# Two-layer hybrid block with eight routed experts: the smallest expert in halves, the router ahead of the modulation, another final norm

### What is the reference?

```python
x = x + mx[2] * (ox @ w_out[layer])
tokens = modulate(rms_norm(x, norm2_g[layer]), mx[3], mx[4])   # norm * gain * (1 + scale) + shift
logits = (tokens @ router_w).astype(jnp.float32)               # 256 x 8
top_logit, top_idx = lax.top_k(logits, 2)
gate = jax.nn.softmax(top_logit, axis=-1)
...
hid = jax.nn.silu(xb @ w_gate[e]) * (xb @ w_up[e])             # 1024 -> 3584
y = hid @ w_down[e]                                            # 3584 -> 1024
...
x = x + mx[5] * y                                              # y: sum of gate * expert rows
return rms_norm(x, final_g)
```

### What does the change do?

An order of nine static items replaces eight: the one-group item 7 is run in two parts, chunks 0 and 1 before item 6 and chunks 2 and 3 after it. Each part gathers its tokens, scatters and adds its own share of the output. The ring's positions run on across the parts (24 and 18 pieces). The gather of a next item is issued only where a static next item exists; spilled items gather for themselves.

The logits are formed from `xT` before the norm: the router's weights are multiplied by `modv[1][:, 32:40]` (the scale with the gain), the product with `xT` is packed four blocks at a time into 32-row strips and folded, then multiplied by each token's inverse root and added to the router's product with the shift. The row turns follow the choice of experts and are issued in two halves.

The addition of an item's rows goes straight into `xT`, multiplied by `modv[1][:, 40+k]`, in place of `yacc`. The final norm is taken on rows: `xT` is turned, ScalarE squares with a sum along the row, and VectorE scales by the inverse root and a gain that was loaded to all partitions.

```diff
+WHOLE = (0, 1, 2, 3)
+PLAN = ((0, WHOLE), (1, WHOLE), (2, WHOLE), (3, WHOLE), (4, WHOLE), (5, WHOLE), (7, (0, 1)), (6, WHOLE), (7, (2, 3)))
+STATIC = len(PLAN)
...
+            def raw_logits():
+                pe.wait_ge(*when("router_scaled", 0))
+                o = product("raw")
+                for half in range(2):
+                    for j in range(4):
+                        k = 4 * half + j
+                        pe.wait_ge(*drained(("wo", 1, k)))
+                        ins = mm(o[GROUP * j:GROUP * (j + 1), 0:LAT], router_mod[:, k, :], xT[:, k, CTX:TOK],
+                                 half == 0, half == 1)
+                ins.then_inc(*filled("raw"))
+
+            def logits():
+                pe.wait_ge(*when("router_shift", 0))
+                o = product("logits")
+                mm(o[:, 16:24], const("ones"), shift_row)
+                pe.wait_ge(*drained("raw"))
+                for t in range(2):
+                    ins = mm(o[:, 8 * t:8 * t + 8], raw_rows[:, t * P:(t + 1) * P], const("fold"))
+                ins.then_inc(*filled("logits"))
...
-            pe.wait_ge(*when("mod", (3, DT - 1)))
-            pe.wait_ge(*when("router_in", 0))
-            key = "logits"
-            o = product(key)
-            for t in range(2):
-                for k in range(DT):
-                    ins = mm(o[:, t * 8:t * 8 + 8], hT[:, k, CTX + t * P:CTX + (t + 1) * P], router[:, k, :],
-                             k == 0, k == DT - 1)
-            ins.then_inc(*filled(key))
...
+            for q in range(2):
+                pe.wait_ge(*when("mod", (3, 4 * q + 3)))
+                for t in range(2):
+                    key = ("row", t, q)
+                    o = product(key)
+                    for j in range(4):
+                        ins = turn(o[:, j * P:(j + 1) * P], hT[:, 4 * q + j, CTX + t * P:CTX + (t + 1) * P])
+                    ins.then_inc(*filled(key))
...
+                n, mid = len(cs), len(cs) // 2
                 gate_up(0)
                 if deferred:
                     scatter(u - 1)
                 lin_up(0)
...
+                for i in range(1, n):
+                    if i > 1:
+                        down(i - 2)
+                    if i == mid + 1:
+                        turn_spread()
+                    gate_up(i)
+                    turn_hidden(i - 1)
+                    lin_up(i)
+                down(n - 2)
+                if n == mid + 1:
+                    turn_spread()
+                turn_hidden(n - 1)
+                if type(u) is int and u + 1 < STATIC:
+                    pe.wait_ge(moe_silu_ready, at0 + n)
+                    gather(u + 1)
+                down(n - 1)
...
-            norm(4, CTX)
-            pe.wait_ge(*when("mod", (4, DT - 1)))
-            for t in range(2):
-                for q in range(2):
+            for q in range(2):
+                pe.wait_ge(*when("final_rows", q))
+                for t in range(2):
                     key = ("out", t, q)
-                    o = product(key)
+                    o = open_bank(pe, key, 2 * t + q)
                     for j in range(4):
-                        ins = turn(o[:, j * P:(j + 1) * P], hT[:, 4 * q + j, CTX + t * P:CTX + (t + 1) * P])
+                        ins = turn(o[:, j * P:(j + 1) * P], xT[:, 4 * q + j, CTX + t * P:CTX + (t + 1) * P])
                     ins.then_inc(*filled(key))
...
-                for j in range(4):
-                    y = yacc[:, 2 * j:2 * j + 2, :]
-                    part = psum[4 + j][:, :].rearrange("p (k n) -> p k n", k=2)
-                    ins = v.tensor_copy(y, part) if type(u) is int and u == 0 else v.tensor_tensor(y, y, part, ALU.add)
-                    ins.then_inc(moe_added, 1)
+                for k in range(DT):
+                    ins = v.scalar_tensor_tensor(out=xT[:, k, CTX:TOK], in0=psum[4 + k // 2][:, k % 2 * LAT:(k % 2 + 1) * LAT],
+                                                 scalar=modv[1][:, 40 + k, 0:1], in1=xT[:, k, CTX:TOK],
+                                                 op0=ALU.mult, op1=ALU.add)
+                    if k % 2:
+                        ins.then_inc(moe_added, 1)
...
-            for k in range(DT):
-                v.scalar_tensor_tensor(out=xT[:, k, CTX:TOK], in0=yacc[:, k, :], scalar=modv[1][:, 40 + k, 0:1],
-                                       in1=xT[:, k, CTX:TOK], op0=ALU.mult, op1=ALU.add)\
-                    .then_inc(*mark("final_residual", k))
-                if k >= 2:
-                    add_squares(4, k - 1, CTX)
-            norm(4, CTX)
```

More of the change, by code:

```diff
@@ L456, in half, with stream, chunks_of, pieces_before @@
             return ring[:, s * SLOT // 2:(s + 1) * SLOT // 2]
[L458 to L464, removed]
-        assert NPIECE == 3 * HALVES
[L466 to L473, removed]
+        def stream(chunks):
+            order = []
+            for i, c in enumerate(chunks):
+                order += [("w1", c, b) for b in parts(c)] + [("w3", c, b) for b in parts(c)]
+                if i:
+                    order += [("w2", chunks[i - 1], b) for b in parts(chunks[i - 1])]
+            return order + [("w2", chunks[-1], b) for b in parts(chunks[-1])]
+        NPIECE = len(stream(WHOLE))
+        assert NPIECE == 3 * HALVES
+        def chunks_of(u):
+            return PLAN[u][1] if type(u) is int else WHOLE
+        def pieces_before(u):
+            return sum(len(stream(c)) for _, c in PLAN[:u]) if type(u) is int else (u - 1) * NPIECE
+        def chunks_before(u):
+            return sum(len(c) for _, c in PLAN[:u]) if type(u) is int else (u - 1) * 4
+        def column(u):
+            return PLAN[u][0] if type(u) is int and u < STATIC else u - 1
+        def moe_slot(u, n):
+            return ((pieces_before(u) if type(u) is int else 0) + n + 4) % HALVES
+        def slot_fills(u, n):
+            if type(u) is int:
+                return ((pieces_before(u) + n) // HALVES + 1) * 16
+            return (u - 1) * 48 + (n // HALVES + 1) * 16
+        def done_at(u, kind, c):
+            return pieces_before(u) + max(n for n, (k, cc, b) in enumerate(stream(chunks_of(u))) if (k, cc) == (kind, c)) + 1
+        assert pieces_before(STATIC) == EXPERTS * NPIECE and chunks_before(STATIC) == 4 * EXPERTS
         def width(c):
@@ L582, in _ @@
                 held.pop(s, None)
-            for u in range(EXPERTS):
+            for u in range(STATIC):
                 if u == 1:
                     sp.wait_ge(ints_ready, 1)
-                expert(u, sp.value_load(ints[0:1, u:u + 1], min_val=0, max_val=EXPERTS - 1) if u else 0)
+                i = column(u)
+                expert(u, sp.value_load(ints[0:1, i:i + 1], min_val=0, max_val=EXPERTS - 1) if u else 0)
             n_over = sp.value_load(ints[0:1, 0:1], min_val=0, max_val=SPILL)
@@ L663, in norm @@
                 ins.then_inc(*filled(("ss", n)))
+                if n == 3:
+                    logits()
                 pe.wait_ge(*when("inverse_root", n))
@@ L1279, in item @@
                 G = groups(u)
+                cs, at0 = chunks_of(u), chunks_before(u)
+                first_item = type(u) is int and u == 0
+                order = {k: n for n, k in enumerate(stream(cs))}
                 def piece(kind, c, b):
-                    n = PIECE[kind, c, b]
-                    pe.wait_ge(moe_slot_full[moe_slot(n)], u * 48 + (n // HALVES + 1) * 16)
-                    return half(moe_slot(n))
+                    n = order[kind, c, b]
+                    pe.wait_ge(moe_slot_full[moe_slot(u, n)], slot_fills(u, n))
+                    return half(moe_slot(u, n))
                 def up(kind, c):
@@ L1337, in down @@
                                 at = (g * per + x) * P + j * GROUP
[L1338 to L1342, removed]
+                                for s in range(4):
+                                    ins = mm(psum[6 + g // 2][GROUP * s:GROUP * (s + 1), g % 2 * 256:(g % 2 + 1) * 256],
+                                             mhT[:, at:at + GROUP], w[:, q, s * 256:(s + 1) * 256],
+                                             (i, b, q) == (0, 0, 0) and g % 2 == 0,
+                                             (i, b, q) == (len(cs) - 1, parts(c)[-1], 1) and (g % 2 == 1 or g == G - 1))
                         ins.then_inc(moe_used, 1)
@@ L1356, in item @@
                 lin_up(0)
[L1357 to L1373, removed]
+                for i in range(1, n):
[14 more added lines that the diff above has]
+                down(n - 1)
             pe.wait_ge(moe_sel_ready, 1)
             gather(0)
-            for u in range(EXPERTS):
+            for u in range(STATIC):
                 item(u, u > 0)
-            scatter(EXPERTS - 1)
+            scatter(STATIC - 1)
             pe.wait_ge(ints_ready, 1)
@@ L1383, in _ @@
                 with pe.If(o < n_over):
-                    item(o + EXPERTS, False)
-                    scatter(o + EXPERTS)
-            norm(4, CTX)
```

(194 more changed lines are left out.)

119 lines of the change are left out of this document (61 added, 58 removed).

### What did one profiled run look like?

How to read it: one execution, slowest core, us unless ns; L and a number is a source line. 1 busy time by engine, 2 the same in 40 slices (tenths; PEclk the granted TensorE clock), 3 DMA queues, 4 the chain that set the end, 5 groups by cost and what they waited for, 6 DMA issues and landing times.

```text
span 2301.5 us, 61082 instructions
## 1 busy us (share of the span) xinstructions
PE 2142.3 (93%) x28103; PEld 1442.1 (63%) x28103; DVE 582.5 (25%) x1308; ACT 343.3 (15%) x750; POOL 341.3 (15%) x345
## 2 busy tenths in 40 slices
PE   6998889889999999898898899999999999999975
PEld 3545558548874885476697667666766676666743
DVE  2144553335430440244553300010010101010012
ACT  3104442111000000213531200000000000000001
POOL 1924255000000000393380000000000000000000
PEclk9999999999999999999899899999999999999986
DMA  8222364441222312031000999999899999988895
GB/s 314 99 85 74 131 237 138 160 146 49 98 74 73 98 67 93 12 135 37 1 4 5 383 386 347 404 408 371 275 370 355 351 382 341 377 287 295 281 359 209
DMA packets 173050, 478.22 MB, mean 208 GB/s; under 512 B 11018, under 2 KB 35962, under 8 KB 172666
## 3 DMA queue, kind: packets, MB, share of 16 engines
q1 hardware_dynamic: 170064, 473.95, 56.1%
q10 hardware_dynamic: 2730, 0.34, 0.1%
HBM read 473.21 MB, written 1.05 MB: 206 GB/s over the span
## 4 chain that ended last, share of the span: by engine, by line
PE 46%; DMA 2%; DVE 1%; issue 1%; ACT 1%; SPq 0%; DVEq 0%; ACTq 0%
PE bank L610 44%; DMA ring<-in_moe_w_dram 2%; PE bank L613 2%; DVE ring L2081 0%; ACT hT L1404 0%; ACT ring L1404 0%; DVE hT L1823 0%; ACT L1404 0%; DVE hT L1805 0%; DVE work L1805 0%; DVE ring L2075 0%; DVE small L2026 0%; SPq L579 0%; ACT small L1404 0%; DVE hT L2015 0%
## 5 line engine op out<-in xcount | busy, mean ns | idle before, releaser
L610 PE MATMUL bank<-ring,hT 128*32 128x256 f32 (+2 forms) x12032 | 622.7, 355 | 23.6 <-DMA ring<-in_moe_w_dram 12.2
L610 PEld LDWEIGHTS bank<-ring,hT 128*32 128x32 f32 (+1 forms) x12032 | 406.3, 112 | 229.7 <-issue 29.0
L610 PE MATMUL bank<-hT,ring 128*128 128x256 f32 (+1 forms) x1392 | 438.5, 473 | 11.4 <-ACT hT L1404 5.5
L610 PE MATMUL bank<-ring 64*64 64x64 f32 (+5 forms) x5376 | 363.2, 256 | 34.4 <-ACT ring L1404 15.9
L610 PEld LDWEIGHTS bank<-hT,ring 128*128 128x128 f32 x1392 | 267.2, 194 | 169.0 <-issue 134.9
L610 PEld LDWEIGHTS bank<-ring 64*64 64x64 f32 (+3 forms) x5376 | 302.8, 145 | 88.9 <-issue 51.6
L610 PE MATMUL bank<-ring,gates 128*32 128x256 f32 x5152 | 295.0, 387 | 11.3 <-DMA ring<-in_moe_w_dram 8.3
L610 PEld LDWEIGHTS bank<-ring,gates 128*32 128x32 f32 x5152 | 181.1, 112 | 116.5 <-DMA ring<-in_moe_w_dram 11.4
L1404 ACT ACTIVATE gates<-bank 128x512 f32<-128x512 f32 (+3 forms) x130 | 57.3, 492 | 1005.9 <-PE bank L613 610.2
L2427 DVE TENSOR_TENSOR gates<-gates,bank 128x512 f32<-128x512 f32 (+3 forms) x50 | 27.6, 581 | 666.4 <-PE bank L610 666.4
L610 PE MATMUL bank<-work,ring 128*128 128x512 f32 x352 | 151.6, 593 | 1.3 <-issue 0.7
(11 more groups left out here) (200 smaller groups left out, 1258.5 us busy)
## 6 DMA issues: line engine op xcount, KB each, us to landing
ring<-in_moe_w_dram SPq DMA_DIRECT2D x336, 1024.0 KB, 7.6
ring<-in_ada_w_dram SPq DMA_DIRECT2D x24, 2048.0 KB, 8.9
ring<-in_ffn_w_dram SPq DMA_DIRECT2D x23, 1024.0 KB, 8.0
ring<-in_w_in_dram SPq DMA_DIRECT2D x10, 2048.0 KB, 8.3
ring<-in_ffn_w_dram SPq DMA_DIRECT2D x5, 2048.0 KB, 7.8
ring<-in_w_out_dram SPq DMA_DIRECT2D x4, 2048.0 KB, 8.6
ring<-in_w_in_dram SPq DMA_DIRECT2D x2, 1024.0 KB, 16.4
table<-const_table SPq DMA_DIRECT2D x1, 1890.0 KB, 12.9
```

The source lines that it names most:

```text
L610: return nc.tensor.matmul(o, w, x, start=start, stop=stop)
```

### How fast was the old version?

| | before |
|---|---|
| median of 3 runs | 2302.05 us (2301.2 to 2308.94) |
| profiled execution, its own time | 2303.48 us |
| its span in the profile | 2301.5 us |
| mean granted TensorE clock | 0.968 of full speed |
| PE busy | 2142.3 us (93%) |
| DVE, ACT, POOL busy | 582.5, 343.3, 341.3 us |
| HBM read | 473.21 MB, 206 GB/s over the span |
| loads of expert weights | 336 of 1024 KB |

### What happened to the run time?

Change in run time: -1.7%.

The kernel took 2264.09 us (median of four runs, 2261.16 to 2267.27) against 2305.05 us for the kernel before on the same chip: a ratio of 0.9827, 95% interval 0.9802 to 0.9852, which is 1.7% less.

What follows compares the result with a forecast made beforehand. The one-group item was taken as bound by piece arrival, with router and tail work alone on the path. Savings of 33 us (halves), 9 (router) and about 7 (tail), together 49, gave 2253 us, range 2238 to 2274.

Steps and rivals of the forecast that it cites:

- the three places of the gain: Last eighth of the expert stage 33 us, router 9 us, tail about 7 us; together 49 us.
- the halves: End of the expert stage: one-group item split around the four-group one, 210 us in place of 242.6, 33 us less.
- the router: Logits from hT (6.99 us) leave the path, row turns start at half the modulation: first gather 9 us sooner.
- the tail: Last 25 us: separate residual, squares and 3.23 us scaling become row addition, squares while copying, four scalings: about 7 us less.
- the four-group item: Between the parts of the one-group item: in 161 us up to 66 MB can land against 44 used, refilling the ring.
- the first half: One-group item's first 24 pieces, 14 already loaded: ten take 26 us against 24 of TensorE work; about 28 with gather and scatter.
- The second half: One-group item's last part, after the four-group item: ring full again, four more pieces needed, about 21 us, near TensorE's 18.
- The gather that is no longer issued: In the last item: the gather for an item that never comes goes too; no size given.
- The strongest way to no gain: Four-group item: queue delivers only 288 GB/s, waits merely move, two more boundaries eat other gains: 2302 us; same 0.03, slower 0.02.
- some 40 us of waiting: One-group item, 81.8 us: a group costs TensorE about 41.6 us, the rest is waiting for its 42 pieces.

### Why was the prediction right, and where a size was off?

The forecast was 2253 us (2238 to 2274), 49 us under the 2302 us known then; measured were 2264.09 beside 2305.05, and the spans of the two profiles differ by 41.2 us. The direction and the three places of the gain were right. The sum was too large by 8 us: 4.2 in the halves, 2.35 at the router, 0.55 in the tail, and 0.67 that the stretch between became longer. If faster means by 2% or more, the measured 1.7% falls short of it; the forecast had put 0.95 on faster and 0.03 on the same time, and was too sure there.

**The main cause is the small expert's transfers.** A one-group item uses a 1 MB piece in 0.92 us, but a piece lands only every 2.56 us, and its 42 pieces are three times what the ring holds. So in the kernel before most of its 81.8 us passed at the pace of the landing. With the item whole again at its old place, and the rest of the change kept, the kernel took 2287.11 us against 2264.09: 23 us, or 24.9 us between the closes of the items. With only a quarter or less of that item's bytes loaded and all its products kept, it took 43 us in place of 80. The halves work because 24 and 18 pieces leave few to wait for beyond those that have been loaded when a half begins (TensorE's waits for pieces fell from 20.6 to 4.1 us), and because the four-group item between them takes 157 us for pieces that could land in 42 x 2.56 = 107.5 us, so that the ring fills again. A heavy item behind the small one is not enough: with the small item whole and ahead of the four-group one the kernel took 2285.62 us, no better than with it last. Nor are any two parts: with parts of 36 and 6 pieces around the four-group item it took 2290.46 us.

**The step that was mis-sized: the first half, put at 28 us with "14 of them already in the ring".** The saving of the halves was put at 33 us; between the closes it was 28.8, of which the halves themselves gave 24.9 and 1.7 was luck: the last 128 products of the four-group item ran at a granted clock of 0.80 in the profile before (8.80 us) and of 1.00 in the one after (7.11 us). The first half took 33.9 us. In effect 11 pieces were ahead of TensorE, not 14. When the ring was full, 12.0 pieces of the coming items had been moved and the other two slots held pieces that TensorE was still using; and a piece was used 2.6 us after its bytes had been moved, which is one more. With 11, the first half comes out at 13 x 2.56 = 33.3 us, the part of 36 pieces at 64.0 (measured 63.9) and the whole item at 79.4 (80.2 to 82.2). The work at the boundary was put too low as well: besides its own pieces that stretch holds the scatter of the item before (2.87 us) and the gather for the next (5.30 us), and TensorE was busy for 30.4 of 34 us, so that with all 14 pieces it would not have come to 28 either. The second half was 22.9 for 21 forecast, the four-group item 157.05 for 161.

**The gather that is no longer issued** was named as a gain beside the sum and is hardly one: with the small item whole and last, with and without that gather, it took 81.8 and 80.2 us. Its products of 4.28 us had run while the last pieces were landing.

**The router: 9 us forecast, 6.65 measured at the first gather.** From the last residual (1273.02 us before, 1274.97 after) to the gather the way became shorter by 8.6 us, so the mechanism was sized well, as far as the traces tell; the router wasn't undone by itself. The rest was lost ahead of it. The output projection's 32 products took 8.86 us before and 10.12 after, at a mean granted clock of 0.81 and 0.71. In four kernels that differ from the kernel after only in how the small item is run, the same products took 8.86 to 9.99 us, so that this is scatter between runs rather than the change: from the start of the projection to the gather it is 30.2 us before and 21.6 to 22.8 us in all five kernels with the new router.

**The tail: 7 us forecast, 6.45 measured** (25.24 to 18.79 us). It is 18.8 to 19.2 us in the four profiles with the new norm that end on a part of the one-group item; it wasn't undone by itself.

**The strongest way to no gain did not come.** It had the 288 GB/s beside the four-group item as all that the queue delivers there. With an emptier ring that item moved 408 GB/s in its first 60 us and 357 over its whole length, and TensorE waited for one piece, 1.6 us. The low rate beside a busy TensorE meant that no slot was free.

**The clock was a symptom.** The forecast read some 40 us of waiting from the one-group item's 81.8 us. TensorE's waits for pieces there were 20.6 us; most of the rest was products at the lower clock. Between 2208 and 2268 us of the kernel before the granted clock was 0.77 of full speed, a mix of the 2.4 and the 1.2 GHz level: a piece took 1.07 us where the engine had the higher level and 1.94 at the lower. Since the next piece came only 2.56 us after the last, either was short enough, and the lower level cost nothing in this stretch. The Trainium skill, "TensorE: Matmul & The Clock Gate", section "HAM oscillation — how this bites in real kernels", describes how waits on transfers between short pieces of work bring the clock down again and again, and puts the loss at half of the time spent at the low rate. The trace agrees with the first: with the waits the granted clock was 0.84 over the small item, and 1.00 where few bytes were loaded and nothing was waited for. The loss isn't there in this stretch, because the transfers would have taken the time anyway.

### What carries over to other kernels?

Where items of unequal work share one stream of equal weights, compare the time that an item's pieces need to land with the time that the engine needs to use them. A light item with more pieces than the ring holds costs the time of their landing wherever it stands whole: 80.2 us last and 82.2 us ahead of the heavy item here, for 43 us of products. Cut it so that each part needs few pieces beyond those loaded when it begins, and put a heavy item between the parts, in which the ring fills again. Here 24 and 18 pieces did it, 36 and 6 did not, and other cuts weren't tried; each part costs a gather and a scatter of its own. Count as loaded ahead what the trace shows landed, not the number of slots: here 11 of 14. A low transfer rate beside a busy engine may be a full buffer and not a limit, which the same item showed when it began with an emptier ring. A low clock beside waits may cost nothing, which was told by loading fewer bytes with all the products kept.

### What did the runs show of the hardware?

One queue kept 405 to 408 GB/s from HBM for 60 us at a time with 1 MB loads: 405 beside a TensorE that waited for each piece (2208 to 2268 us of the kernel before), and 408 beside one that was busy for 58.9 of 60 us with the four-group item at a granted clock of 1.00 (2062 to 2122 us of the kernel after). The full use of TensorE did not slow the loads.

The same 128 products at the end of the four-group item, with no wait in them, took 7.11 us in three kernels at a granted clock of 1.00, 8.80 us in the kernel before at 0.80, and 9.80 and 9.75 us at 0.72 in the kernels with parts of 36 and 6 pieces and with few bytes. In the 35 us ahead of them TensorE had idled for 1.2 us at most in all six; why the clock fell in three of them isn't known. Here the lower clock did cost time, since no transfer was waited for.

Stretches of the program that no edit touched differed by several microseconds between the kernels: the output projection of layer 1 began at 1262.25 to 1271.73 us in five kernels that are the same up to there. Differences of that size between single profiles are better read between two events near the edit than from the start.
